# Norms of latent keys and queries: the squares are added on VectorE, and TensorE multiplies one sum by ones

## The chip, the cores and the metric

The kernel runs on one core of a Trainium2 chip. The metric is the device time of one execution in microseconds (us), as the median of several runs. The core has TensorE (PE in the profile), VectorE (DVE), ScalarE (ACT), GpSimd (POOL) and SyncE (SP, which issues DMAs). Each engine works through its own list in order; semaphores hold one back until another has come far enough.

## What is computed

One step of a hybrid decoder layer: half a SwiGLU network, latent attention beside a convolution module, cross attention into a memory, and a second half network. The change lies in the projection between the first network and the attention. Cut to that:

```
def rmsnorm(x, g):
    return x * rsqrt(mean(x * x, axis=-1) + EPS) * g
z = rmsnorm(x, mix_norm) @ w_in
cq, ckv, kr, uc = split(z, [384, 640, 672])       # queries, keys, rope keys, convolution
q = rmsnorm(cq, q_norm) @ w_q_up
c_kv = rmsnorm(ckv, kv_norm)
a, gt = split(uc, 2); u = a * sigmoid(gt)
```

There are 1056 tokens (1024 of the prompt, 8 x 4 of the decoding requests). The two norms that matter are those of `cq` (384 wide) and `ckv` (256 wide).

## The kernel before

Activations lie transposed: features on the 128 partitions, tokens along the row. The 1056 tokens are cut into three tiles of 352 (`NTT` = 3, `TT` = 352). So `ckv` is 2 planes of 128 features and `cq` 3 planes, each in three tiles, all in the buffer `z`.

A sum over features crosses partitions, so TensorE makes it: a matmul with a 128 x 128 matrix of ones puts the sum of a plane's squares on every partition. A norm (class `Norm`, `kv_n` for keys and `q_n` for queries) takes these steps for each tile tt: ScalarE squares plane k into one of three slots of `sq_mix` (`squares`, L631); TensorE multiplies each plane's squares by `ones` and accumulates in PSUM bank 6 or 7 (`sum`, L654); ScalarE takes the root (`root`, L638), VectorE the reciprocal (`recip`, L677), and VectorE scales the planes (`scaled`, L684). With three slots for 6 or 9 squares, a square waits (semaphore `norm_sums`) until the matmul that read its slot is done.

These steps are laid by hand between products with `w_in`. The last stretch of that projection makes the convolution's values and gates: for j = 0 to 3, first the values (s = 0), then the gates (s = 1), each for three tiles. One tile is here called a unit; unit n = 6j + 3s + tt has 24 matmuls (8 planes, three each: high by high L421, low by high L424, high by low L425) and fills one bank. After unit n TensorE calls `between(n)`. VectorE takes each unit out of PSUM (`conv_values` L3672, `conv_gates` L3678), ScalarE makes the sigmoid of the gates (L3263), and VectorE multiplies values by it (L3683). GpSimd splits the next weights in high and low (a CAST, L2429, and a subtraction, L2435) as soon as TensorE has begun the unit group before them, that is, at units 6, 9, 12 and so on.

Hand-written order before: `between(5)` sums key tiles 0 and 1 (4 matmuls), `between(6)` key tile 2 (2), `between(8)` query tiles 0 and 1 (6), `between(9)` query tile 2 (3). VectorE's list is: values of j = 0, the rotated keys (L3693 to L3697, ending in `kr_f`), gates of j = 0, key reciprocals and scaling, values of j = 1, two query reciprocals, gates of j = 1, the rest of the query norm. ScalarE's list is: key squares, roots 0 and 1, sigmoids of j = 0, root 2, query squares, and so on. Unit 9 and the two after it need only the gates of j = 0 taken out of their banks.

Of the kernel before, what the change touches and what calls it, by code (L numbers as in the profile page):

```python
# [20 lines left out]
ALU = mybir.AluOpType  # L21
# [33 lines left out]
NTT = 3  # L55
# [110 lines left out]
def hybrid_layer(nc, a, o):  # L166

    ctx = ExitStack()
    with ctx:
# [44 lines left out]
        ones = const[:, C_ONES:C_ONES + P]  # L214
# [178 lines left out]
        ps = ctx.enter_context(nc.psum_tensor("ps", [P, 8, 512], F32))  # L393
# [80 lines left out]
        steps = Steps(nc.vector, chain)  # L474
# [65 lines left out]
        sel4 = const[QK_NOPE:QK, C_SEL:C_SEL + P]  # L540
        fold = const[:, C_FOLD:C_FOLD + P]
        ident_r = const[QK_NOPE:QK, C_IDENT + QK_NOPE:C_IDENT + QK]
        un_done = sem("un_done")
        uy_f = uy[:, :, :].rearrange("p a b -> p (a b)")
        cw_f = conv_w[:, :, :].rearrange("p a b -> p (a b)")
        q_rows = q_lat[:, :, :, :, :].rearrange("p k b h t -> p k b (h t)")
# [47 lines left out]


        norm_ends = [0, 0, 0]

        class Norm:
            s_sq, s_ms, s_rt, s_rs, s_xn, s_hi, s_lo = (
# [41 lines left out]
            def highs(self, act):  # L641
                for tt, k in self.split_order:
                    c0, w = self.tiles[tt]
                    act.wait_ge(self.s_xn, self.of + tt * self.n + k + 1)
                    act.activation(self.hi(k, c0, w), self.src(k, c0, w), ACT.Copy).then_inc(self.s_hi, 1)

            def sum(self, pe, tt):
                w = self.tiles[tt][1]
                if tt >= 2:
                    pe.wait_ge(self.s_rt, self.ot + tt - 1)  # L650
                for k in range(self.n):
                    i = tt * self.n + k
                    pe.wait_ge(self.s_sq, self.of + i + 1)
                    pe.matmul(ps[:, 6 + tt % 2, 0:w], ones, self.nt["sq"][:, i % 3, 0:w],  # L654
                              start=(k == 0), stop=(k == self.n - 1)).then_inc(self.s_ms, 1)

            def lows(self, pool):
                for i, (tt, k) in enumerate(self.split_order[:self.lows_here]):
# [1549 lines left out]
        def xq(k):  # L2208
# [285 lines left out]
        def _(pe):  # L2494
# [126 lines left out]
            def between(n):  # L2621


                if n == 0:
                    pe.wait_ge(table_in, 32)
                    keys_turned_rope(0)
                    keys_turned_rope(1)
                elif n == 3:
                    keys_turned_rope(2)
                elif n == 5:  # L2630
                    pe.wait_ge(kr_done, NTT)
                    kv_n.sum(pe, 0)
                    kv_n.sum(pe, 1)
                elif n == 6:
                    kv_n.sum(pe, 2)
                elif n == 8:
                    pe.wait_ge(kv_n.s_rt, kv_n.ot + NTT)
                    q_n.sum(pe, 0)
                    q_n.sum(pe, 1)
                elif n == 9:  # L2640
                    q_n.sum(pe, 2)
                elif 12 <= n <= 12 + QT:
                    kv_turned(n - 12)
                elif n == 21:
                    pe.wait_ge(kvt_act, 2 * QT)
                    pe.matmul(ps[0:QK_ROPE, 7, 0:NS], sel, kr_f[QK_NOPE:QK, SEQ:T], start=True, stop=True).then_inc(krs_mm[0], 1)
                elif n >= 22:
                    state_turned(n - 22)
# [31 lines left out]
            for k in range(4):  # L2680
                mm = pe.transpose(ps[0:PAST, 6, k * P:(k + 1) * P], uy[:, 1 + k, SEQ:SEQ + PAST], ident)
            mm.then_inc(cs_mmx[0], 1)
            pe.wait_ge(un_done, 4)
            for k in range(4):
                mm = pe.transpose(ps[0:NS, 7, k * P:(k + 1) * P], u_new[:, k, :], ident)
            mm.then_inc(cs_mmx[0], 1)
# [224 lines left out]
            for i in range(3, TURNS):  # L2911
# [3 lines left out]
                      start=True, stop=True).then_inc(ql_mm, 1)  # L2915
# [679 lines left out]
        def _(dve):  # L3595
# [4 lines left out]
            for q in range(4):  # L3600
                for n, i in enumerate(X_OF_WINDOW[q]):
                    c0, w = TOK[i]
# [68 lines left out]
                    for u, cut in conv_input(j, tt):  # L3671
                        dve.tensor_tensor(u, cut(ps), cut(rs), ALU.mult).then_inc(z_dve, 1)  # L3672

            def conv_gates(j):
                for tt in range(NTT):
                    dve.wait_ge(z_mm, 6 * NTT + 2 * NTT * j + NTT + tt + 1)
                    dve.wait_ge(u_mul, 4 * j + (1, 2, 4)[tt])
                    dve.tensor_tensor(sig_t[:, tt, :], ps[:, NTT + tt, 0:TT], rs[:, tt, :], ALU.mult).then_inc(gate_rs, 1)  # L3678
                dve.wait_ge(z_dve, Z_IN + 4 * (j + 1))
                for tt in range(NTT):  # L3680
                    dve.wait_ge(u_sig, NTT * j + tt + NTT + 1)
                    for u, cut in conv_input(j, tt):
                        dve.tensor_tensor(u, u, cut(sig_t), ALU.mult).then_inc(u_mul, 1)  # L3683
# [5 lines left out]
            for tt, (c0, w) in enumerate(TILES):  # L3689
# [5 lines left out]
                steps.mark(dve.tensor_tensor(x, x, cos[:, c0:c0 + w], ALU.mult))  # L3695
                steps.wait()
                dve.tensor_tensor(kr_f[QK_NOPE:QK, c0:c0 + w], x, rope_t[QK_NOPE:QK, 0:w], ALU.add).then_inc(kr_done, 1)  # L3697
            conv_gates(0)
            for tt in range(2):
                kv_n.recip(dve, tt)  # L3700
            kv_n.scaled(dve, 0)
# [2 lines left out]
            kv_n.scaled(dve, 2)  # L3704
            conv_values(1)
            for tt in range(2):
                q_n.recip(dve, tt)
            conv_gates(1)
            q_n.scaled(dve, 0)
            q_n.recip(dve, 2)  # L3710
# [25 lines left out]
            dve.wait_ge(un_done, 4)  # L3736
# [405 lines left out]
```

## Time and profile before

| quantity | value |
| --- | --- |
| median of 3 runs | 2472.63 us (2468.5 to 2476.36) |
| span of the profiled execution | 2466.4 us; no time of its own is listed beside the span |
| PE busy | 2405.5 us, 98% of the span |
| DVE busy | 1453.1 us, 59% |
| ACT, POOL busy | 953.6 us (39%), 1128.7 us (46%) |

The span runs from the first to the last instruction of one profiled execution. The timeline has one row for each run of like instructions: start in us from the span's start, duration of the whole run in us, engine, line, operation, output<-inputs, shapes, how many, and in brackets how long the engine sat idle before it and who ended that. Matmuls overlap in the pipeline, so the distance between two starts, not a duration, is what one costs. A row of windows gives a stretch, then for PE, PEld, DVE, ACT and POOL the busy time and number of instructions, then the granted TensorE clock (1.00 is 2.4 GHz, 0.50 is 1.2 GHz), the DMA share and GB/s.

### The profile page before, as it was taken

The page shows a single profiled execution, that of the slowest core. Times are in us where ns is not written, and L with a number is a line of the kernel's source. Part 1 is how long each engine was busy: PE and PEld are TensorE (multiplying, and loading weights), DVE is VectorE, ACT ScalarE, POOL GpSimd, SP SyncE. Part 2 cuts the span into 40 slices and gives each one's busy share as a digit, 9 for nine tenths or more (in the row PEclk, how much of TensorE's full clock was granted, in tenths as well). Part 3 has the DMA queues.
Part 4 walks back from the last instruction along what each step waited for, and adds up shares of the span by engine and source line. Part 5 has one row for each costly group of instructions (what it writes and reads, how often), then busy time and mean ns, then how long its engine had stood idle before and what let it go on. Part 6 is the DMA issues. An engine that isn't in the chain of part 4 may idle for free.

```text
span 2466.4 us, 48314 instructions
## 1 busy us (share of the span) xinstructions
PE 2405.5 (98%) x18463; PEld 2254.4 (91%) x18463; DVE 1453.1 (59%) x2659; ACT 953.6 (39%) x2018; POOL 1128.7 (46%) x821
## 2 busy tenths in 40 slices
PE   7999999999999999999999999999999999999998
PEld 7999999999999988666777999889999999999998
DVE  6644545467883647765777771443764444456786
ACT  7323333343341335555543330342532333334335
POOL 2657777787823250002120222012375777777771
PEclk9999999999999999999999999999999999999999
DMA  4112323254333122006564311431111232325432
GB/s 126 35 52 91 104 90 104 91 170 149 113 102 88 43 74 74 1 1 265 188 226 131 137 44 61 146 125 47 44 41 55 82 112 82 113 82 179 149 104 79
DMA packets 191279, 246.57 MB, mean 100 GB/s; under 512 B 9768, under 2 KB 152457, under 8 KB 186262
## 3 DMA queue, kind: packets, MB, share of 16 engines
q1 hardware_dynamic: 187007, 205.11, 26.7%
q0 software_dynamic: 3584, 37.75, 3.9%
q8 instruction: 101, 1.65, 0.3%
q10 hardware_dynamic: 543, 1.69, 0.2%
q14 instruction: 44, 0.36, 0.0%
HBM read 197.93 MB, written 42.80 MB: 98 GB/s over the span
## 4 chain that ended last, share of the span: by engine, by line
PE 57%; ACT 3%; DVE 2%; issue 1%; POOL 0%; ACTq 0%; DVEq 0%
PE ps L1428 6%; PE ps L1423 6%; PE ps L1427 5%; PE ps L424 4%; PE ps L425 4%; PE ps L421 4%; PE ps L1530 2%; PE ps L1534 2%; PE ps L1533 2%; PE ps L2770 2%; PE ps L2740 2%; PE ps L2785 1%; PE ps L2752 1%; PE ps L2881 1%; PE ps L3094 1%; PE ps L2961 1%
## 5 line engine op out<-in xcount | busy, mean ns | idle before, releaser
L1423 PE MATMUL ps<-op_hi_S,home_hi 128*128 128x264 f32 x1280 | 364.2, 285 | 0.0
L1428 PE MATMUL ps<-op_hi_S,home_lo 128*128 128x264 f32 x1280 | 364.0, 284 | 0.0
L1427 PE MATMUL ps<-op_lo_S,home_hi 128*128 128x264 f32 x1280 | 363.6, 284 | 0.0
L1821 DVE TENSOR_TENSOR ps<-st_copy,ps 128x264 f32<-128x264 f32 x196 | 85.6, 437 | 333.5 <-PE ps L1428 294.2
L1423 PE MATMUL ps<-op_hi_A,home_hi 128*128 128x264 f32 x960 | 273.4, 285 | 0.0
L1427 PE MATMUL ps<-op_lo_A,home_hi 128*128 128x264 f32 x960 | 272.9, 284 | 0.0
L1428 PE MATMUL ps<-op_hi_A,home_lo 128*128 128x264 f32 x960 | 272.8, 284 | 0.0
L2429 POOL CAST w_hi<-w_raw 128x1024 fp32r<-128x1024 f32 x40 | 42.0, 1049 | 491.1 <-PE ps L421 162.1
L1958 POOL TENSOR_TENSOR home_lo<-home_v,home_hi 128x512 fp32r<-128x512 f32 x160 | 212.3, 1337 | 73.7 <-ACT home_hi L1550 73.7
L1428 PEld LDWEIGHTS ps<-op_hi_S,home_lo 128*128 128x128 f32 x1280 | 240.9, 188 | 0.0
L1427 PEld LDWEIGHTS ps<-op_lo_S,home_hi 128*128 128x128 f32 x1280 | 240.9, 188 | 0.0
L1423 PEld LDWEIGHTS ps<-op_hi_S,home_hi 128*128 128x128 f32 x1280 | 240.5, 188 | 0.0
L421 PE MATMUL ps<-h_hi,w_hi 128*128 128x352 f32 x696 | 228.9, 329 | 5.5 <-DVEq L3618 2.9
L1530 PE MATMUL ps<-g_hi,home_hi 128*128 128x264 f32 x768 | 221.4, 288 | 5.5 <-DVE x_res L1899 5.5
L424 PE MATMUL ps<-h_lo,w_hi 128*128 128x352 f32 x696 | 224.7, 323 | 0.0
L425 PE MATMUL ps<-h_hi,w_lo 128*128 128x352 f32 x696 | 224.5, 323 | 0.0
L1958 POOL TENSOR_TENSOR home_lo<-f_raw,home_hi 128x512 fp32r<-128x512 f32 x120 | 156.2, 1316 | 139.5 <-ACT home_hi L1550 139.5
L1533 PE MATMUL ps<-g_lo,home_hi 128*128 128x264 f32 x768 | 219.0, 285 | 0.0
L1534 PE MATMUL ps<-g_hi,home_lo 128*128 128x264 f32 x768 | 218.6, 285 | 0.0
L1899 DVE SCALAR_TENSOR_TENSOR x_res<-ps,x_res 128x264 f32<-128x264 f32 x448 | 173.9, 424 | 50.0 <-PE ps L1534 47.8
L1428 PEld LDWEIGHTS ps<-op_hi_A,home_lo 128*128 128x128 f32 x960 | 180.9, 188 | 0.0
L1427 PEld LDWEIGHTS ps<-op_lo_A,home_hi 128*128 128x128 f32 x960 | 180.9, 188 | 0.0
(438 smaller groups left out, 6513.0 us busy)
## 6 DMA issues: line engine op xcount, KB each, us to landing
g_v<-g_keep SPq DMA_DIRECT2D x56, 528.0 KB, 3.7
f_raw<-in_ffn_w_gate SPq DMA_DIRECT2D x44, 512.0 KB, 4.0
f_raw<-in_ffn_w_up SPq DMA_DIRECT2D x44, 512.0 KB, 4.0
g_keep<-st SPq DMA_DIRECT2D x16, 1320.0 KB, 6.0
f_raw<-in_ffn_w_down SPq DMA_DIRECT2D x28, 512.0 KB, 4.2
g_keep<-st SPq DMA_DIRECT2D x16, 528.0 KB, 2.7
span_raw<-in_ffn_w_down SPq DMA_DIRECT2D x16, 512.0 KB, 5.4
ring<-in_cache_mem_k SPq DMA_DIRECT2D x16, 512.0 KB, 4.0
```

The costliest lines, as they stand in the source:

```text
L421: mm = pe.matmul(out, w_hi[:, slot, c0:c0 + m], hi, start=start, stop=False)
L424: pe.matmul(out, w_hi[:, slot, c0:c0 + m], lo, start=False, stop=False)
L425: return pe.matmul(out, w_lo[:, slot, c0:c0 + m], hi, start=False, stop=stop)
L1423: mm = pe.matmul(out, w, xhi[:, k, q], start=self.STARTS[unit] and k == 0, stop=False, skip_group_check=True)
L1427: pe.matmul(out, w, xlo[:, k, q], start=False, stop=False, skip_group_check=True)
L1428: mm = pe.matmul(out, lo, xhi[:, k, q], start=False, stop=self.STOPS[unit] and k == KH - 1, skip_group_check=True)
L1530: mm = pe.matmul(out, whi, xhi, start=(p in self.SPAN_STARTS and i == 0), stop=False, skip_group_check=True)
L1533: pe.matmul(out, whi, xlo, start=False, stop=False, skip_group_check=True)
L1534: mm = pe.matmul(out, wlo, xhi, start=False, stop=(p in self.SPAN_STOPS and i == 1), skip_group_check=True)
L1821: dve.tensor_tensor(out, a, b, op).then_inc(self.evicted, 1)
L1899: dve.scalar_tensor_tensor(out=x, in0=ps[:, self.SPAN_BANKS[j], 0:QW], scalar=0.5, in1=x, op0=ALU.mult, op1=ALU.add).then_inc(self.added, 1)
L1958: pool.tensor_tensor(home_lo[h][:, :], src[:, :], home_hi[h][:, :].bitcast(F32), ALU.subtract).then_inc(self.low[0], 1)
```

## The change

For each tile of each norm VectorE adds the planes of squares into the first plane's slot (`planes_added`), and TensorE multiplies only that sum by ones: 1 matmul for a tile instead of 2 or 3. The semaphore `un_done` is used for this too, so later waits on it are raised by 6. The matmul of key tile 2 moves from after unit 6 to after unit 7, the query tiles 0 and 1 from after unit 8 to after unit 9, and query tile 2 from after unit 9 to after unit 10. The additions stand in VectorE's list as the diff shows.

```
--- before.py
+++ after.py
@@ -540,7 +540,6 @@
         sel4 = const[QK_NOPE:QK, C_SEL:C_SEL + P]
         fold = const[:, C_FOLD:C_FOLD + P]
         ident_r = const[QK_NOPE:QK, C_IDENT + QK_NOPE:C_IDENT + QK]
-        un_done = sem("un_done")
         uy_f = uy[:, :, :].rearrange("p a b -> p (a b)")
         cw_f = conv_w[:, :, :].rearrange("p a b -> p (a b)")
         q_rows = q_lat[:, :, :, :, :].rearrange("p k b h t -> p k b (h t)")
@@ -594,6 +593,7 @@
 
 
         norm_ends = [0, 0, 0]
+        un_done = sem("planes_added_and_un_done")
 
         class Norm:
             s_sq, s_ms, s_rt, s_rs, s_xn, s_hi, s_lo = (
@@ -644,15 +644,27 @@
                     act.wait_ge(self.s_xn, self.of + tt * self.n + k + 1)
                     act.activation(self.hi(k, c0, w), self.src(k, c0, w), ACT.Copy).then_inc(self.s_hi, 1)
 
+            def planes_added(self, dve, tt):
+                w = self.tiles[tt][1]
+                first = self.nt["sq"][:, tt * self.n % 3, 0:w]
+                for k in range(1, self.n):
+                    i = tt * self.n + k
+                    dve.wait_ge(self.s_sq, self.of + i + 1)
+                    if k > 1:
+                        steps.wait()
+                    add = dve.tensor_tensor(first, first, self.nt["sq"][:, i % 3, 0:w], ALU.add)
+                    if k < self.n - 1:
+                        steps.mark(add)
+                    else:
+                        add.then_inc(un_done, 1)
+
             def sum(self, pe, tt):
                 w = self.tiles[tt][1]
                 if tt >= 2:
                     pe.wait_ge(self.s_rt, self.ot + tt - 1)
-                for k in range(self.n):
-                    i = tt * self.n + k
-                    pe.wait_ge(self.s_sq, self.of + i + 1)
-                    pe.matmul(ps[:, 6 + tt % 2, 0:w], ones, self.nt["sq"][:, i % 3, 0:w],
-                              start=(k == 0), stop=(k == self.n - 1)).then_inc(self.s_ms, 1)
+                pe.wait_ge(un_done, self.ot + tt + 1 - NORMS_BEFORE)
+                pe.matmul(ps[:, 6 + tt % 2, 0:w], ones, self.nt["sq"][:, tt * self.n % 3, 0:w], start=True,
+                          stop=True).then_inc(self.s_ms, self.n)
 
             def lows(self, pool):
                 for i, (tt, k) in enumerate(self.split_order[:self.lows_here]):
@@ -2214,6 +2226,7 @@
         Z_IN = 2 * NTT + 5 * NTT + 4
         rope_w_gained = sem("rope_weights_gained")
         z_dve, z_mm, gate_rs = sem("z_dve"), sem("z_mm"), sem("conv_gate_scaled")
+        NORMS_BEFORE = norm_ends[1]
         kv_n = Norm(2, KV_LORA, G_KV, TILES, nt_mix, lambda k, c0, w: z[:, 3 + k, c0:c0 + w],
                     lambda k, c0, w: ckv_hi[:, k, c0:c0 + w], lambda k, c0, w: ckv_lo[:, k, c0:c0 + w], False, False)
 
@@ -2631,13 +2644,13 @@
                     pe.wait_ge(kr_done, NTT)
                     kv_n.sum(pe, 0)
                     kv_n.sum(pe, 1)
-                elif n == 6:
+                elif n == 7:
                     kv_n.sum(pe, 2)
-                elif n == 8:
+                elif n == 9:
                     pe.wait_ge(kv_n.s_rt, kv_n.ot + NTT)
                     q_n.sum(pe, 0)
                     q_n.sum(pe, 1)
-                elif n == 9:
+                elif n == 10:
                     q_n.sum(pe, 2)
                 elif 12 <= n <= 12 + QT:
                     kv_turned(n - 12)
@@ -2680,7 +2693,7 @@
             for k in range(4):
                 mm = pe.transpose(ps[0:PAST, 6, k * P:(k + 1) * P], uy[:, 1 + k, SEQ:SEQ + PAST], ident)
             mm.then_inc(cs_mmx[0], 1)
-            pe.wait_ge(un_done, 4)
+            pe.wait_ge(un_done, 2 * NTT + 4)
             for k in range(4):
                 mm = pe.transpose(ps[0:NS, 7, k * P:(k + 1) * P], u_new[:, k, :], ident)
             mm.then_inc(cs_mmx[0], 1)
@@ -3671,12 +3684,14 @@
                     for u, cut in conv_input(j, tt):
                         dve.tensor_tensor(u, cut(ps), cut(rs), ALU.mult).then_inc(z_dve, 1)
 
-            def conv_gates(j):
+            def conv_gates(j, meanwhile=None):
                 for tt in range(NTT):
                     dve.wait_ge(z_mm, 6 * NTT + 2 * NTT * j + NTT + tt + 1)
                     dve.wait_ge(u_mul, 4 * j + (1, 2, 4)[tt])
                     dve.tensor_tensor(sig_t[:, tt, :], ps[:, NTT + tt, 0:TT], rs[:, tt, :], ALU.mult).then_inc(gate_rs, 1)
                 dve.wait_ge(z_dve, Z_IN + 4 * (j + 1))
+                if meanwhile:
+                    meanwhile()
                 for tt in range(NTT):
                     dve.wait_ge(u_sig, NTT * j + tt + NTT + 1)
                     for u, cut in conv_input(j, tt):
@@ -3695,7 +3710,9 @@
                 steps.mark(dve.tensor_tensor(x, x, cos[:, c0:c0 + w], ALU.mult))
                 steps.wait()
                 dve.tensor_tensor(kr_f[QK_NOPE:QK, c0:c0 + w], x, rope_t[QK_NOPE:QK, 0:w], ALU.add).then_inc(kr_done, 1)
-            conv_gates(0)
+            kv_n.planes_added(dve, 0)
+            kv_n.planes_added(dve, 1)
+            conv_gates(0, lambda: kv_n.planes_added(dve, 2))
             for tt in range(2):
                 kv_n.recip(dve, tt)
             kv_n.scaled(dve, 0)
@@ -3704,7 +3721,10 @@
             kv_n.scaled(dve, 2)
             conv_values(1)
             for tt in range(2):
-                q_n.recip(dve, tt)
+                q_n.planes_added(dve, tt)
+            q_n.recip(dve, 0)
+            q_n.planes_added(dve, 2)
+            q_n.recip(dve, 1)
             conv_gates(1)
             q_n.scaled(dve, 0)
             q_n.recip(dve, 2)
@@ -3733,7 +3753,7 @@
                 dve.tensor_copy(u_new[:, k, :].rearrange("p (b w) -> p b w", b=DEC_BATCH), new).then_inc(un_done, 1)
 
             dve.wait_ge(st_dve, 8)
-            dve.wait_ge(un_done, 4)
+            dve.wait_ge(un_done, 2 * NTT + 4)
             dve.wait_ge(z_mm, 14 * NTT)
             dve.wait_ge(pages_in, 16 * HALF_PAGES)
             dve.tensor_scalar(rows[:, :], pages[:, :], float(ROWS), const[:, C_ROW:C_ROW + 1], ALU.mult,
```

VectorE's list, from the last rotated keys to the scaling of key tile 2, in the program before (`sq_mix` holds squares, `rt_mix` roots, `rs_mix` reciprocals, `sig_t` gates, `uy` values, `z` the planes; in brackets what is waited for):

```order
L3697 TENSOR_TENSOR kr_f<-z,rope_t 32x352 [waits dve_chain]
L3678 TENSOR_TENSOR sig_t<-ps,rs_block 128x352 [waits u_mul,z_mm] x3
L3683 TENSOR_TENSOR uy<-uy,sig_t 128x352 [waits u_sig,z_dve]
```

The same place in the changed program:

```order
L3712 TENSOR_TENSOR kr_f<-z,rope_t 32x352 [waits dve_chain]
L655 TENSOR_TENSOR sq_mix<-sq_mix 128x352 [waits norm_squares] x2
L3691 TENSOR_TENSOR sig_t<-ps,rs_block 128x352 [waits u_mul,z_mm] x3
L655 TENSOR_TENSOR sq_mix<-sq_mix 128x352 [waits norm_squares,z_dve]
L3698 TENSOR_TENSOR uy<-uy,sig_t 128x352 [waits u_sig] x2
```

The additions for key tiles 0 and 1 now stand ahead of the three gates of j = 0, and that of tile 2 between the gates and their products.

VectorE's list behind the values of j = 1, in the changed program:

```order
L3685 TENSOR_TENSOR uy<-ps,rs_block 128x8x4
L655 TENSOR_TENSOR sq_mix<-sq_mix 128x352 [waits norm_squares]
L655 TENSOR_TENSOR sq_mix<-sq_mix 128x352 [waits dve_chain,norm_squares]
L655 TENSOR_TENSOR sq_mix<-sq_mix 128x352 [waits norm_squares]
L655 TENSOR_TENSOR sq_mix<-sq_mix 128x352 [waits dve_chain,norm_squares]
L689 RECIPROCAL rs_mix<-rt_mix 128x352 [waits norm_roots,norm_scaled]
L655 TENSOR_TENSOR sq_mix<-sq_mix 128x352 [waits norm_squares]
L655 TENSOR_TENSOR sq_mix<-sq_mix 128x352 [waits dve_chain,norm_squares]
L689 RECIPROCAL rs_mix<-rt_mix 128x352 [waits norm_roots,norm_scaled]
L3691 TENSOR_TENSOR sig_t<-ps,rs_block 128x352 [waits u_mul,z_mm] x3
```

Before, the two reciprocals stood there alone; now two additions for each query tile stand ahead of them and between them.

TensorE's list after unit 9, in the changed program, where before three matmuls of query tile 2 stood:

```order
L425 MATMUL ps<-h_hi,w_lo 128x352
L666 MATMUL ps<-sq_mix,const 128x352 [waits planes_added_and_un_done,norm_roots]
L666 MATMUL ps<-sq_mix,const 128x352 [waits planes_added_and_un_done]
L421 MATMUL ps<-h_hi,w_hi 128x352 [waits conv_gate_scaled]
```

The two matmuls of query tiles 0 and 1 stand side by side, each behind a wait for VectorE.

## Rows read from the trace of the kernel before

**Rows 1.** The page: span, and busy time of each engine.

```profile
span 2466.4 us, 48314 instructions
...
PE 2405.5 (98%) x18463; PEld 2254.4 (91%) x18463; DVE 1453.1 (59%) x2659; ACT 953.6 (39%) x2018; POOL 1128.7 (46%) x821
```

**Rows 2.** Windows, 820 to 840 us.

```profile
820.00:840.00 20.00, 20.00 (x112) 18.20 (x111) 17.81 (x19) 10.72 (x19) 6.79 (x4) 1.00 0.11 27
```

**Rows 3.** Timeline of PE: matmuls by ones, and the second product after them.

```profile
817.09 2.53 PE L654 MATMUL ps<-sq_mix,const 128*128 128x352 f32 x8
...
819.62 0.32 PE L424 MATMUL ps<-h_lo,w_hi 128*128 128x352 f32 x1
...
832.18 3.71 PE L654 MATMUL ps<-sq_mix,const 128*128 128x352 f32 x12
...
835.89 0.32 PE L424 MATMUL ps<-h_lo,w_hi 128*128 128x352 f32 x1
...
839.57 1.94 PE L654 MATMUL ps<-sq_mix,const 128*128 128x352 f32 x6
...
841.50 0.32 PE L424 MATMUL ps<-h_lo,w_hi 128*128 128x352 f32 x1
```

**Rows 4.** Timeline of DVE, 820 to 846 us.

```profile
822.15 2.60 DVE L3683 TENSOR_TENSOR uy<-uy,sig_t 128x352 f32<-128x352 f32 x4 [4.34 <-ACT sig_t L3263]
824.67 4.55 DVE L677 RECIPROCAL rs_mix<-rt_mix 128x352 f32<-128x352 f32 x2
...
830.16 2.35 DVE L677 RECIPROCAL rs_mix<-rt_mix 128x352 f32<-128x352 f32 x1
832.43 1.98 DVE L684 SCALAR_TENSOR_TENSOR z<-z,gains,rs_mix 128x352 f32<-128x352 f32 x4
...
834.32 1.44 DVE L3672 TENSOR_TENSOR uy<-ps,rs_block 128x352 f32<-128x352 f32 x4
...
845.38 0.53 DVE L3678 TENSOR_TENSOR sig_t<-ps,rs_block 128x352 f32<-128x352 f32 x1 [4.76 <-PE ps L425]
```

**Rows 5.** Timeline of ACT, 816 to 825 us.

```profile
817.88 0.50 ACT L631 ACTIVATE sq_mix<-z 128x352 f32<-128x352 f32 x1 [24.41 <-PE ps L654]
...
821.55 1.27 ACT L3263 ACTIVATE sig_t<-sig_t 128x352 f32<-128x352 f32 x3
```

**Rows 6.** Timeline of DVE and PE, 805 to 810 us.

```profile
805.87 2.60 DVE L3697 TENSOR_TENSOR kr_f<-z,rope_t 32x352 f32<-32x352 f32 x1
808.61 0.75 PE L2598 MATMUL ps<-z,const 32*32 32x352 f32 x2 [0.66 <-DVE kr_f L3697]
```

**Rows 7.** Timeline of POOL, 832 to 840 us.

```profile
836.19 1.04 POOL L2429 CAST w_hi<-w_raw 128x1024 fp32r<-128x1024 f32 x1 [12.76 <-PE ps L421]
837.31 2.40 POOL L2435 TENSOR_TENSOR w_lo<-w_raw,w_hi 128x1024 fp32r<-128x1024 f32 x1
```

**Rows 8.** Timeline, 850 to 853 us; then lines L776, L744: ns min/median/max.

```profile
850.58 2.56 POOL L2435 TENSOR_TENSOR w_lo<-w_raw,w_hi 128x1024 fp32r<-128x1024 f32 x1
...
850.80 2.73 DVE L3683 TENSOR_TENSOR uy<-uy,sig_t 128x352 f32<-128x352 f32 x1
...
L776 DVE SCALAR_TENSOR_TENSOR h_lo<-x_res,gains,h_hi x36: 571/577/2721, 704.7 to 1440.0; 128x352 fp32r<-128x352 f32 x36
...
L744 DVE TENSOR_TENSOR acc_cross<-acc_cross,sq_cross x24: 510/518/2726, 1418.5 to 1459.9; 128x352 f32<-128x352 f32 x24
```

**Rows 9.** Timeline of PE at two waits, and the windows behind each.

```profile
543.08 0.40 PE L1530 MATMUL ps<-g_hi,home_hi 128*128 128x264 f32 x1 [2.77 <-DVE x_res L1899]
...
544.50:547.90 3.40, 3.40 (x18) 3.40 (x17) 2.03 (x4) 2.13 (x4) 3.40 (x4) 0.50 0.00 0
548.00:551.40 3.40, 3.40 (x30) 3.40 (x29) 3.40 (x10) 2.05 (x3) 3.40 (x3) 1.00 0.80 235
...
726.75 0.41 PE L421 MATMUL ps<-h_hi,w_hi 128*128 128x352 f32 x1 [2.91 <-DVEq L3618]
...
726.80:730.20 3.40, 3.40 (x22) 3.40 (x22) 3.40 (x3) 1.58 (x4) 2.84 (x2) 1.00 0.78 213
```

More of the change, by code:

```diff
@@ L542, in hybrid_layer @@
         ident_r = const[QK_NOPE:QK, C_IDENT + QK_NOPE:C_IDENT + QK]
-        un_done = sem("un_done")
         uy_f = uy[:, :, :].rearrange("p a b -> p (a b)")
@@ L596, in hybrid_layer @@
         norm_ends = [0, 0, 0]
+        un_done = sem("planes_added_and_un_done")
         class Norm:
@@ L645, in highs, with planes_added @@
                     act.activation(self.hi(k, c0, w), self.src(k, c0, w), ACT.Copy).then_inc(self.s_hi, 1)
+            def planes_added(self, dve, tt):
+                w = self.tiles[tt][1]
+                first = self.nt["sq"][:, tt * self.n % 3, 0:w]
+                for k in range(1, self.n):
+                    i = tt * self.n + k
+                    dve.wait_ge(self.s_sq, self.of + i + 1)
+                    if k > 1:
+                        steps.wait()
+                    add = dve.tensor_tensor(first, first, self.nt["sq"][:, i % 3, 0:w], ALU.add)
+                    if k < self.n - 1:
+                        steps.mark(add)
+                    else:
+                        add.then_inc(un_done, 1)
             def sum(self, pe, tt):
@@ L650, in sum @@
                     pe.wait_ge(self.s_rt, self.ot + tt - 1)
[L651 to L655, printed above, removed]
+                pe.wait_ge(un_done, self.ot + tt + 1 - NORMS_BEFORE)
+                pe.matmul(ps[:, 6 + tt % 2, 0:w], ones, self.nt["sq"][:, tt * self.n % 3, 0:w], start=True,
+                          stop=True).then_inc(self.s_ms, self.n)
             def lows(self, pool):
@@ L2216, in hybrid_layer @@
         z_dve, z_mm, gate_rs = sem("z_dve"), sem("z_mm"), sem("conv_gate_scaled")
+        NORMS_BEFORE = norm_ends[1]
         kv_n = Norm(2, KV_LORA, G_KV, TILES, nt_mix, lambda k, c0, w: z[:, 3 + k, c0:c0 + w],
@@ L2633, in between @@
                     kv_n.sum(pe, 1)
-                elif n == 6:
+                elif n == 7:
                     kv_n.sum(pe, 2)
-                elif n == 8:
+                elif n == 9:
                     pe.wait_ge(kv_n.s_rt, kv_n.ot + NTT)
@@ L2639, in between @@
                     q_n.sum(pe, 1)
-                elif n == 9:
+                elif n == 10:
                     q_n.sum(pe, 2)
@@ L2682, in _ @@
             mm.then_inc(cs_mmx[0], 1)
-            pe.wait_ge(un_done, 4)
+            pe.wait_ge(un_done, 2 * NTT + 4)
             for k in range(4):
@@ L3672, in conv_values, with conv_gates @@
                         dve.tensor_tensor(u, cut(ps), cut(rs), ALU.mult).then_inc(z_dve, 1)
-            def conv_gates(j):
+            def conv_gates(j, meanwhile=None):
                 for tt in range(NTT):
@@ L3679, in conv_gates @@
                 dve.wait_ge(z_dve, Z_IN + 4 * (j + 1))
+                if meanwhile:
+                    meanwhile()
                 for tt in range(NTT):
@@ L3697, in _ @@
                 dve.tensor_tensor(kr_f[QK_NOPE:QK, c0:c0 + w], x, rope_t[QK_NOPE:QK, 0:w], ALU.add).then_inc(kr_done, 1)
-            conv_gates(0)
+            kv_n.planes_added(dve, 0)
+            kv_n.planes_added(dve, 1)
+            conv_gates(0, lambda: kv_n.planes_added(dve, 2))
             for tt in range(2):
@@ L3706, in _ @@
             for tt in range(2):
-                q_n.recip(dve, tt)
+                q_n.planes_added(dve, tt)
+            q_n.recip(dve, 0)
+            q_n.planes_added(dve, 2)
+            q_n.recip(dve, 1)
             conv_gates(1)
@@ L3735, in _ @@
             dve.wait_ge(st_dve, 8)
-            dve.wait_ge(un_done, 4)
+            dve.wait_ge(un_done, 2 * NTT + 4)
             dve.wait_ge(z_mm, 14 * NTT)
```

## The prediction

> **What bounds the kernel now.** The page comes first: of a span of 2466.4 us TensorE is busy 2405.5 us, 98%, and no other engine is over 59% [rows 1]. The windows come next: in the stretch of the change, 820 to 840 us, TensorE is busy 20.00 of 20.00 us at the granted clock 1.00, while VectorE is busy 17.81 us [rows 2]. So TensorE bounds the stretch, each matmul taken off it is worth its full slot, and each wait put into it costs its full length. But VectorE has about 2 us to spare there, and its list matters as soon as TensorE waits for it. The timelines tell the rest. On TensorE the four groups of matmuls by ones stand between products with no idle time [rows 3]. VectorE works from 822.15 to about 840.6 us without a pause and then sits idle for 4.76 us until unit 10 ends [rows 4]. The reader is to see there that VectorE is behind TensorE at the time of units 7 to 9 and ahead of it again from unit 10 on.
>
> **What is removed.** The second product after a group shows what the group cost, because products stand at a steady distance. From 835.89 to 839.57 us there are 23 products, so one takes 0.160 us and a unit of 24 takes 3.84 us [rows 3]. The group at 832.18 holds 6 matmuls (12 passes in the trace); the second product behind it starts 3.71 us later, and without the group it would start 0.16 us later, so it cost 3.55 us, 0.59 each. The group at 817.09 gives (2.53 - 0.16) / 4 = 0.59, that at 839.57 gives (1.93 - 0.16) / 3 = 0.59 [rows 3]. Of 15 such matmuls 9 go: **-5.3 us**, all on TensorE. This is the gain if nothing waits.
>
> **After unit 5.** Now key tiles 0 and 1 are added by VectorE. The addition for tile 0 stands where VectorE is free (its gates come later) and its squares lie ready: it costs TensorE nothing. The addition for tile 1 needs square 3, and square 3 needs the slot that the matmul of tile 0 reads. Before, TensorE had the other matmuls of tiles 0 and 1 to do meanwhile. Now it waits: the matmul of tile 0 starts at 817.09 as before, square 3 runs from 817.88 to 818.38 [rows 5]. ScalarE to VectorE takes 0.10 us (the first of three sigmoids from 821.55, 0.50 long, then VectorE at 822.15) [rows 4, 5]. An addition of this shape takes 0.52 us [rows 8]. VectorE to TensorE takes 0.14 us (805.87 + 2.60 = 808.47, then 808.61) [rows 6]. So the matmul of tile 1 starts at 818.38 + 0.10 + 0.52 + 0.14 = 819.14 instead of 817.09 + 0.59 = 817.68: **+1.5 us**. Behind the waiting addition VectorE's three gates of j = 0 are queued; unit 9, which needs them taken, is ten microseconds off, so this costs TensorE nothing. Unit 6 then starts at 819.73, where it started at 817.09 + 2.37 = 819.46 before.
>
> VectorE's long run is pushed back a little: the gates come after the addition, square 5 waits for the late matmul, and the sigmoids follow it. I take 0.5 us late for everything from 822.15 on; the bounds are 0.3 (unit 6's own lateness) and 0.8 (that and one addition in the way).
>
> **Units 6 to 9.** TensorE gets ahead: units 6 and 7 end at 819.73 + 7.68 = 827.41, the matmul of key tile 2 (added by then) takes 0.59, unit 8 ends at 831.84 and unit 9 at 835.68. Before, unit 9 began at 832.18 + 3.55 = 835.73, so TensorE is 3.9 us early there and VectorE 0.5 us late. Next to be late are the additions for the query tiles, which stand behind the values of j = 1. If VectorE's operations kept their durations, these values would be done at 835.8 + 0.5 = 836.3 (834.32 + 1.44) [rows 4], two additions with their hand-over 1.1 us later, and TensorE would start at 837.5: a wait of 1.8 us.
>
> They don't keep them, I think. GpSimd starts to split the next weights as soon as unit 9 begins: its CAST stood 0.46 us behind that start (836.19), its subtraction ran from 837.31 for 2.40 us [rows 7]. Then VectorE was at two reciprocals [rows 4]. Now it is at the scaling of key tiles 1 and 2. While GpSimd subtracts from 850.58 to 853.14, a VectorE operation of the same kind, both inputs in SBUF, takes 2.73 us and ends 0.39 behind GpSimd's; additions into a sum take 0.518 us at the median and up to 2.726, a scaling with a tensor input 0.577 and up to 2.721 [rows 8]. So CAST at 831.84 + 0.46 = 832.30 to 833.34, subtraction 833.42 to about 835.9. The second reciprocal row ended at 832.51 and ends at 833.0 now; the first scaling is held until 833.34 + 0.4 = 833.8, the second until 835.9 + 0.4 = 836.3, and two more take 0.5 each [rows 4]: 837.3. The values take 1.4 (834.32 to 835.76): 838.7, the additions 1.1: 839.8, TensorE starts at 839.9: a wait of **+4.2 us** behind unit 9.
>
> The Trainium skill (SBUF — State Buffer, section "SBUF: two separate sides") says that VectorE with two SBUF inputs and GpSimd take turns on one pair of ports, held for the whole instruction. Rows 8 agree, with 2.73 us beside GpSimd's subtraction. The rule speaks against the change: by it the wait behind unit 9 is 4.2 us, and without it 1.8 us.
>
> Then query tile 1: the matmul of tile 0 starts at 839.9, its three squares can start 0.79 later (817.88 behind 817.09) and take 1.27 like the three sigmoids [rows 3, 5], so they end at 841.96. The second addition starts 0.10 later and takes 0.52, TensorE 0.14 later: 842.7. The matmul of tile 0 alone would have ended its slot at 840.5: **+2.2 us**. Square 3 before had the same tie, but four more matmuls of 0.59 us covered it. The last query tile is summed after unit 10, 3.84 us later. Behind the additions VectorE has a reciprocal (2.3 us [rows 4]), then the additions for it: 842.6 + 2.3 + 1.1 = 846.0, and TensorE needs it at 842.7 + 0.59 + 3.84 = 847.1. It is covered by 1 us. Behind that the second reciprocal and the gates of j = 1 fill the 4.76 us in which VectorE was idle [rows 4]; the last gate comes after unit 11 as before, and all that follows keeps its distance to TensorE.
>
> **The clock.** TensorE would do one matmul in some 7 us. After a wait of 2.77 us at 543.08 the granted clock was 0.50 in 544.50 to 547.90, with 18 matmuls where the next 3.40 us had 30 at 1.00: (30 - 18) / 30 x 3.4 = 1.4 us lost. After a wait of 2.91 us at 726.75 it stayed at 1.00 [rows 9]. A longer pair of waits is more likely than not to bring such a fall, part of it inside the second wait: I take **+1.2 us**, with 0 and 2.8 (two such stretches) as bounds.
>
> The Trainium skill (TensorE: Matmul & The Clock Gate, section "The HAM clock gate") says that TensorE's clock falls to 1.2 GHz after it has been idle and comes back after sustained work. The trace bears it out for the wait of 2.77 us and not for that of 2.91 us [rows 9]. By the rule the sum has the fall in it for certain, and without it the sum is 2.6 us.
>
> **The sum** against the profiled span: -5.3 + 1.5 + 4.2 + 2.2 + 1.2 = **+3.8 us**, 2470.2 us. The span of before is 6.2 us under the median of the three runs, so the median would be 2472.6 + 3.8 = **2476.4 us**, 0.15% slower. The three runs before lie within 7.9 us, so some 0.3% (7.4 us) is what can be told from no change.
>
> **Rivals.**
> 1. VectorE isn't held by GpSimd there (another moment, or the first to come keeps the ports). For it: that both must meet within 1 us of each other rests on my 0.5 us and on unit 9's start; against it: GpSimd's two operations last 3.5 us together, and VectorE is at two-input operations all that time. Time: 3.8 - 2.4 = +1.4, and without a fall of the clock +0.2: 2472.8 to 2474.
> 2. TensorE's waits are covered, so the gain comes through: -5.3, 2467.3 us; even with the wait after unit 5 it is -3.8, 2468.8. For it: the matmuls are later by a unit each. Against it: the ties of square to slot to addition lie within one group, and no unit stands between the two query matmuls.
> 3. Slower beyond 0.3%: the clock. TensorE waits, works at 0.50, and is found idle again at the next wait, so several stretches at the low level follow, each 1.4 us. From 2.6 us without the clock it takes four of them to pass 7.4: +8.2, 2480.8 us. For it: three groups of waits follow each other; against it: between unit 5 and unit 9, and after unit 10, TensorE has long dense work, and the one fall in rows 9 was over by 548.00.
> 4. The change doesn't do what it says: an addition for query tile 2 or the gates come too late and TensorE waits after unit 10 too. It is covered by 1 us in my sum; another meeting with GpSimd (2.2 us) would make +1.2: 2477.6. It stays in my range.
>
> **Chances.** My forecast (+2 to +6) has 0.60, rival 1 0.18, rival 2 0.10, rival 3 0.08, rival 4 0.04. All but rival 3 lie within 0.3% by themselves; with the spread of the runs I give faster 0.03, same 0.86, slower 0.11. Unknown prices (refilling TensorE's pipeline behind a wait, 0 to 0.3 each, three times) are bounds upward; downward rival 2. The range that leaves out two in ten, with a spread of the median of some 3 us, is 2469 to 2482 us.
>
> **What would show it.** In the profile after: six matmuls of `sq_mix` instead of 15; TensorE's waits for VectorE's additions, 1.5 us at the second, about 4 and 2 us at the two query ones, none before the third and sixth; the scaling of key tiles beside GpSimd's CAST and subtraction, one of them over 2 us; the clock 0.50 for a stretch near 840 to 847 us; VectorE idle again before the last gate of j = 1. The prediction is wrong if the query matmuls don't wait, if the scaling isn't held, or if something behind unit 12 moves by itself: I count nothing there.

## The result, and the profile after

The changed kernel takes 2480.22 us (median of 8 runs, 2478.63 to 2481.49) against 2472.95 us (8 runs of the kernel before): 7.3 us slower, ratio 1.0030 with a 95% interval of 1.0021 to 1.0038. The prediction was 2476.4 us with a range of 2469 to 2482: the time lies in the range, and the move is almost twice the +3.8 us of the sum.

The page of the changed kernel has a span of 2479.0 us. VectorE is busy 6 us longer than before, TensorE too, though it has nine matmuls less (compare [rows 1]):

```profile
span 2479.0 us, 48292 instructions
...
PE 2411.3 (97%) x18445; PEld 2259.6 (91%) x18445; DVE 1459.1 (59%) x2668; ACT 953.4 (38%) x2018; POOL 1128.9 (46%) x821
```

TensorE's waits in the changed kernel over the whole span, longest in total first (us in total, times, longest): the new one heads the list.

```profile
PE ps L666 <- DVE sq_mix L655: 7.6, 3, 4.1
PE ps L2765 <- ACT p_t L3336: 5.8, 15, 1.0
```

TensorE's timeline at the matmuls by ones, which answers to [rows 3]. All of it stands 0.9 us later by the clock of the span than a like place in the trace of before (unit 5 ends at 817.96 against 817.09), because the first 30 us of this execution were that much longer. Unit 9 ends at 836.56, against 839.57 before and 835.68 in the prediction, which is the same place once the 0.9 us are added:

```profile
817.96 0.75 PE L666 MATMUL ps<-sq_mix,const 128*128 128x352 f32 x2
819.95 0.83 PE L666 MATMUL ps<-sq_mix,const 128*128 128x352 f32 x2 [1.24 <-DVE sq_mix L655]
...
828.29 0.76 PE L666 MATMUL ps<-sq_mix,const 128*128 128x352 f32 x2
...
840.79 1.51 PE L666 MATMUL ps<-sq_mix,const 128*128 128x352 f32 x2 [4.07 <-DVE sq_mix L655]
844.55 1.51 PE L666 MATMUL ps<-sq_mix,const 128*128 128x352 f32 x2 [2.25 <-DVE sq_mix L655]
```

The bracket counts from the end of the matmul before, which overlaps the next slot. From slot to slot the first wait is 819.95 - (817.96 + 0.59) = 1.40 us, and likewise 840.79 - 836.56 = 4.2 us. The third is 844.55 - (840.79 + 0.59) = 3.2 us, of which 0.6 is the slower matmul at the low clock; in the second profile of this kernel, where that matmul ran at full clock, it is 843.12 - (840.03 + 0.59) = 2.5 us. The third matmul (key tile 2, 828.29) has no bracket: it was covered by unit 7. The two passes of a query matmul take 1.51 us together, where those at 819.95, also behind a wait, took 0.83. The windows tell why:

```profile
839.00:849.10 10.10, 6.06 (x16) 4.58 (x17) 6.83 (x11) 4.69 (x9) 0.00 (x0) 0.50 0.14 41
849.30:855.00 5.70, 5.70 (x35) 5.49 (x35) 2.03 (x3) 0.99 (x2) 0.00 (x0) 1.00 0.00 0
```

The granted clock was at its low level, 1.2 GHz, for 10.1 us, from the middle of the wait behind unit 9 until well into unit 10. TensorE worked for 6.06 us of it.

VectorE's timeline of the same stretch, which answers to [rows 4]:

```profile
830.45 0.98 DVE L696 SCALAR_TENSOR_TENSOR z<-z,gains,rs_mix 128x352 f32<-128x352 f32 x2
831.47 2.35 DVE L689 RECIPROCAL rs_mix<-rt_mix 128x352 f32<-128x352 f32 x1
833.73 4.49 DVE L696 SCALAR_TENSOR_TENSOR z<-z,gains,rs_mix 128x352 f32<-128x352 f32 x4
838.14 1.44 DVE L3685 TENSOR_TENSOR uy<-ps,rs_block 128x352 f32<-128x352 f32 x4
839.50 1.14 DVE L655 TENSOR_TENSOR sq_mix<-sq_mix 128x352 f32<-128x352 f32 x2
843.25 1.15 DVE L655 TENSOR_TENSOR sq_mix<-sq_mix 128x352 f32<-128x352 f32 x2 [2.61 <-ACT sq_mix L631]
```

And GpSimd's, which answers to [rows 7], with ScalarE's squares of query tile 1:

```profile
833.18 1.04 POOL L2442 CAST w_hi<-w_raw 128x1024 fp32r<-128x1024 f32 x1 [8.44 <-PE ps L421]
834.29 2.55 POOL L2448 TENSOR_TENSOR w_lo<-w_raw,w_hi 128x1024 fp32r<-128x1024 f32 x1
...
842.34 1.27 ACT L631 ACTIVATE sq_mix<-z 128x352 f32<-128x352 f32 x3 [10.93 <-PE ps L666]
```

Four scalings took 1.98 us before and take 4.49 now. They stand in 833.73 to 838.22, GpSimd's two operations in 833.18 to 836.84. The values behind them take 1.44 us as before, with GpSimd idle in both traces, and the additions for query tile 0 end at 840.64, 0.15 us ahead of TensorE. VectorE's last row and ScalarE's are the tie of the pair: VectorE sits idle for 2.61 us, until ScalarE has squared the first planes of tile 1, and ScalarE had waited for the matmul of tile 0.

### The profile page after: what moved, and what is told of

The parts are those of the page before. It is cut to its first block, busy times and chain, and to the rows that moved or that the text cites. A ratio compares the mean times of both kernels' runs of the same rounds, so it can differ in the third digit from the quotient of the medians.

```text
span 2479.0 us, 48292 instructions
## 1 busy us (share of the span) xinstructions
PE 2411.3 (97%) x18445; PEld 2259.6 (91%) x18445; DVE 1459.1 (59%) x2668; ACT 953.4 (38%) x2018; POOL 1128.9 (46%) x821
## 4 chain that ended last, share of the span: by engine, by line
PE 62%; ACT 3%; DVE 2%; issue 1%; POOL 0%; ACTq 0%; DVEq 0%
PE ps L1440 6%; PE ps L1435 6%; PE ps L1439 5%; PE ps L421 5%; PE ps L424 5%; PE ps L425 5%; PE ps L1542 2%; PE ps L1546 2%; PE ps L1545 2%; PE ps L2783 2%; PE ps L2753 2%; PE ps L2798 1%; PE ps L2765 1%; PE ps L2894 1%; PE ps L3107 1%; PE ps L2974 1%
```

## The experiments

Theory A: the loss is made in the stretch. The matmuls saved (-5.3 us) are outweighed by three waits, one of which is long because GpSimd holds up VectorE's scaling, and by the low clock behind them. Rivals: VectorE is late by its own list; the low clock has nothing to do with the waits; the loss is an accident of low-clock stretches elsewhere in the span (theory B), or such stretches come with the mere shift of all that follows (theory C).

As a measure of the stretch I take the time from the first matmul of the rotated keys' unit (786.50 us in the trace of before) to the first transposition of the convolution's states behind unit 22 (896.91). It is 110.40 us before, 116.16 in the profile of the changed kernel and 115.61 in a second profile of it. Each stretch is read from one profile, so what hangs on the length of the low clock can differ by half a microsecond. All times "against before" are medians, against runs of the kernel before taken beside them.

| kernel | stretch, us | median against before, us | ratio, 95% interval |
| --- | --- | --- | --- |
| changed, again | 115.61 | 2479.63 - 2472.93 = +6.7 | 1.0031 (1.0019 to 1.0043) |
| filler | 113.32 | 2476.50 - 2472.93 = +3.6 | 1.0018 (1.0009 to 1.0026) |
| pool_late | 113.29 | 2475.74 - 2472.93 = +2.8 | 1.0013 (1.0004 to 1.0022) |
| pair_apart | 113.15 | 2476.85 - 2472.93 = +3.9 | 1.0023 (1.0014 to 1.0032) |
| keys_only | 110.06 | 2474.39 - 2472.79 = +1.6 | 1.0005 (0.9996 to 1.0014) |
| queries_only | 116.67 | 2480.81 - 2472.79 = +8.0 | 1.0035 (1.0022 to 1.0049) |
| all_apart | 106.11 | 2470.10 - 2472.79 = -2.7 | 0.9991 (0.9982 to 1.0001) |
| pair_and_pool | 109.00 | 2472.78 - 2472.79 = 0.0 | 1.0001 (0.9992 to 1.0010) |
| shift_12 | 112.32 | 2474.99 - 2473.24 = +1.8 | 1.0006 (0.9997 to 1.0015) |
| shift_36 | 116.11 | 2478.28 - 2473.24 = +5.0 | 1.0019 (1.0010 to 1.0028) |
| apart_and_pool | 106.65 | 2469.08 - 2473.24 = -4.2 | 0.9987 (0.9978 to 0.9996) |

**The changed kernel again.** No edit.

> The changed kernel once more, as the measure for the other three. If the loss is made where the waits are (theory A), the profile has again three waits for the additions of squares, near 1.2, 4.1 and 2.2 us, and a low clock right behind them; the time is about 7 us over the kernel before. If a good part of the loss is an accident of where low-clock stretches fall elsewhere (theory B), their places differ between two profiles of this kernel and the time too, by 3 us or more.

The waits came out as 1.24, 4.07 and 2.25 us again, to the hundredth. Behind them:

```profile
841.10:847.90 6.80, 4.78 (x14) 4.31 (x15) 5.53 (x6) 4.50 (x9) 0.00 (x0) 0.50 0.00 1
```

Here the clock was low for 6.8 us, not 10.1, and the stretch 0.55 us shorter. It began in the second wait, where in the first profile it had begun in the first one. So the waits are fixed by the program, and the length of the low clock isn't. The two medians, 2480.22 and 2479.63 us, lie 0.6 us apart, where theory B wanted 3 or more.

The mean granted clock of the runs points the same way: 0.9913 over the six runs here, 0.9936 over the 29 of the kernel before beside them. That is an estimated 0.0023 x 2478 / 0.5 = 11 us more at the low level in a run, and the stretch has 6.8 to 10.1 of them.

**Filler: TensorE works while it would wait.**

```
 q_n (after unit 9):
+    filler(6, 24)      # 24 matmuls w_hi x h_hi, 128x352, start and stop
     q_n.sum(pe, 0)
+    filler(7, 12)
     q_n.sum(pe, 1)
```

> The changed kernel with 24 products of no use ahead of the matmul of query tile 0 and 12 ahead of that of tile 1 (their results are overwritten), 3.84 and 1.92 us of TensorE's time, which should fit into its waits of 4.1 and 2.2 us. Theory A (the waits lower the clock, and the low clock costs about 3 us behind them): the clock stays 1.00 from 838 to 850 us, the waits in the profile shrink to under 0.5 us each, and the time is 2.5 to 3.5 us under the changed kernel. Rival (the low clock there is none of the waits' doing, or costs nothing because VectorE bounds): no gain, or a loss of what doesn't fit.

Windows and waits of this kernel:

```profile
838.00:852.00 14.00, 13.44 (x78) 12.28 (x77) 10.97 (x17) 5.63 (x11) 0.00 (x0) 1.00 0.16 39
...
841.94 0.83 PE L666 MATMUL ps<-sq_mix,const 128*128 128x352 f32 x2 [0.22 <-DVE sq_mix L655]
845.02 0.83 PE L666 MATMUL ps<-sq_mix,const 128*128 128x352 f32 x2 [0.34 <-DVE sq_mix L655]
```

36 matmuls more, and the stretch is 2.3 to 2.8 us shorter (115.61 or 116.16 against 113.32), the median 3.1 us lower, though these twelve runs spread over 10 us. The matmul of query tile 0 starts 22.83 us after that of key tile 0 in this kernel and in the changed one, so the filling took up idle time and delayed nothing. The clock stays at 1.00, and the two passes take 0.83 us instead of 1.51. That is the price of the low clock, shown by itself, and TensorE's idleness brought it. What is left, 113.32 - 110.40 = +2.9 us, is waits less matmuls.

**pool_late: GpSimd's split held back.**

```
-with pool.Fori(U_WIN // 2, U_KV // 2) as m:
+with pool.Fori(U_WIN // 2, U_WIN // 2 + 5) as m:
+    split(m, 0)
+    split(m, 1)
+pool.wait_ge(un_done, NTT + 2)
+with pool.Fori(U_WIN // 2 + 5, U_KV // 2) as m:
     split(m, 0)
     split(m, 1)
```

> The changed kernel, but GpSimd splits the weights of the values of j = 2 only after query tiles 0 and 1 are added. Theory A (VectorE's scaling is held up by GpSimd): the scalings of key tiles take 0.57 us each, the wait behind unit 9 falls from 4.1 to about 1.7 us, the one behind it stays 2.2, the split is done some 3 us before unit 12 needs it; the time falls by 2.4 us, more if the shorter pair of waits lowers the clock for a shorter time (to 4). Rival (VectorE is late by its own list): the wait stays 4 us and the time the same.

The same four scalings, and the wait behind unit 9:

```profile
836.46 1.97 DVE L696 SCALAR_TENSOR_TENSOR z<-z,gains,rs_mix 128x352 f32<-128x352 f32 x4
...
841.00 0.83 PE L666 MATMUL ps<-sq_mix,const 128*128 128x352 f32 x2 [1.54 <-DVE sq_mix L655]
844.08 1.51 PE L666 MATMUL ps<-sq_mix,const 128*128 128x352 f32 x2 [2.25 <-DVE sq_mix L655]
...
842.50:849.30 6.80, 5.22 (x16) 4.75 (x17) 5.96 (x6) 4.07 (x8) 3.42 (x2) 0.50 0.04 3
```

The scalings are back at 1.97 us and the wait at 1.54: 2.5 us less, with nothing changed in VectorE's list. The median fell by 3.9 us against the changed kernel. The low clock came all the same, 6.8 us long: the second wait of 2.25 us sufficed with the first.

**pair_apart: a unit between the query matmuls.**

```
# shortened: one line for each branch
-elif n == 9: q_n.sum(pe, 0); q_n.sum(pe, 1)
-elif n == 10: q_n.sum(pe, 2)
+elif n == 9: q_n.sum(pe, 0)
+elif n == 10: q_n.sum(pe, 1)
+elif n == 11: q_n.sum(pe, 2)
```

> The changed kernel with the matmul of query tile 1 after unit 10 and that of tile 2 after unit 11. Theory A: the wait behind unit 9 stays 4.1 us, the second (2.2 us) is gone since square, slot and addition now have a unit of 3.84 us; the low clock is shorter (one stretch of 3.4 us or two instead of three, 1.4 us of loss each); the time falls by 3.5 to 5 us. Rival (what is taken away here comes back at unit 12, where the root of query tile 2 is needed): a gain under 1 us and a new wait behind unit 12.

```profile
839.91 1.51 PE L666 MATMUL ps<-sq_mix,const 128*128 128x352 f32 x2 [4.07 <-DVE sq_mix L655]
846.76 0.75 PE L666 MATMUL ps<-sq_mix,const 128*128 128x352 f32 x2
...
838.10:844.90 6.80, 4.99 (x15) 4.52 (x16) 3.98 (x8) 1.71 (x4) 0.00 (x0) 0.50 0.20 61
```

The second matmul has no wait, the first keeps its 4.07, nothing new stands behind unit 12. The stretch gives 2.5 to 3.0 us and the median 2.8, less than the 3.5 to 5 expected: a single wait of 4.07 us was enough for 6.8 us of low clock, as long as in the second profile of the changed kernel, and half of unit 10 lay in it. What was won is the second wait.

**keys_only and queries_only: each half alone.** In the one, `sum` of the queries is the old loop over planes at the old places, and VectorE's additions for it are gone; in the other, the same for the keys.

> The kernel before with the key norm's half of the change alone: 3 key matmuls instead of 6, the queries as before (one matmul for each plane, after units 8 and 9). Theory A: -1.8 us for three matmuls, +1.2 for the wait after unit 5 and some 0.3 for refilling, no low clock: within 1 us of the kernel before, and from the first sum to the transposing of the states the same length as before to 0.5 us. Rival (VectorE pushed late by the key additions makes TensorE wait later too): over 1 us slower, with a wait at another line.

> The kernel before with the query norm's half alone: 3 query matmuls instead of 9, after units 9, 9 and 10, the keys as before. Theory A: -3.5 us for six matmuls, waits of 3.5 to 4.5 and 2.2 us, and 2 to 3 us of low clock: +5 us in the stretch, the whole loss of the change. The wait of 1.2 us after unit 5 is gone, and the matmuls of the keys are back. Rival (the two halves need each other for the loss, as VectorE is pushed late by the key additions): a wait behind unit 9 under 2.5 us and a time within 2 us of before.

keys_only has the one wait of 1.24 us and a stretch of 110.06: the three matmuls saved pay for it, and 0.3 us is left. Its median is 1.6 us above before, more than the 1 us expected, with an interval that includes no change; TensorE has no new wait at another line, which the rival wanted. queries_only has waits of 3.72 and 2.25 us, clock 0.50 for 10.2 us, and a stretch of 116.67, +6.3 us where +5 was expected:

```profile
PE ps L673 <- DVE sq_mix L655: 6.0, 2, 3.7
...
840.80:851.00 10.20, 7.32 (x20) 5.84 (x21) 7.03 (x8) 4.70 (x9) 0.00 (x0) 0.50 0.06 19
```

The halves add up: -0.3 + 6.3 = +5.9 against +5.2 and +5.8 of the whole. The loss is the query norm's. The key half adds only 0.35 us to its first wait (4.07 against 3.72), which is VectorE's lateness handed on.

**all_apart: a unit between any two sums of one norm.**

```
# shortened: one line for each branch
+elif n == 4: pe.wait_ge(kr_done, NTT); kv_n.sum(pe, 0)
-elif n == 5: pe.wait_ge(kr_done, NTT); kv_n.sum(pe, 0); kv_n.sum(pe, 1)
+elif n == 5: kv_n.sum(pe, 1)
 elif n == 7: kv_n.sum(pe, 2)                 # queries after 9, 10, 11
...
 kv_n.recip(dve, 2)
+q_n.planes_added(dve, 0)
 kv_n.scaled(dve, 1)
 kv_n.scaled(dve, 2)
 conv_values(1)
-for tt in range(2):
-    q_n.planes_added(dve, tt)
+q_n.planes_added(dve, 1)                     # tiles 0 and 1 no longer together
 q_n.recip(dve, 0)
```

> The changed kernel with a unit between any two sums of a norm: keys after units 4, 5 and 7, queries after 9, 10 and 11; VectorE adds query tile 0 before it scales key tiles 1 and 2, and tile 1 after the values of j = 1. Theory A: no wait after unit 5, one under 1.2 us behind unit 9 (the addition may meet GpSimd), none behind 10 and 11, clock 1.00: the saving of 5.3 us comes through but for 1 us, so 4 us under the kernel before and some 11 under the changed one. Rival (a new wait behind units 11 or 12, where root and scaling now come late): a wait there of 1 us or more and no gain over before.

```profile
835.68 0.83 PE L666 MATMUL ps<-sq_mix,const 128*128 128x352 f32 x2 [0.66 <-DVE sq_mix L655]
...
820.00:850.00 30.00, 29.34 (x176) 27.78 (x175) 28.54 (x32) 14.41 (x27) 10.20 (x6) 1.00 0.14 36
```

One wait of 0.66 us is left at the sums, the clock stays at 1.00, and the stretch is 4.3 us shorter than before, 9.5 to 10 shorter than in the changed kernel. The median is 2.7 us under before, with an interval that just touches no change. In the stretch the saving was there all along.

**pair_and_pool: both single repairs.**

> The changed kernel with both single repairs: query matmuls after units 9, 10 and 11, and GpSimd's split held back until query tile 0 is added. Theory A: waits of 1.2 us after unit 5 and 1.5 behind unit 9 alone, no low clock there: -5.3 + 1.2 + 1.5 + 0.4 = 2.2 us under the kernel before in the stretch. Rival (the low clock behind unit 9 comes from something else than the waits): low clock again, and no gain over before.

Waits of 1.24, 1.56 and 0.22 us and clock 1.00 from 838 to 850. Stretch 109.00, 1.4 us under before (2.2 expected: the waits are 0.16 longer from slot to slot, and the third was not foreseen). The median is that of before. pool_late and pair_apart each kept a low clock of 6.8 us; together they have none.

**shift_12 and shift_36: more work, no wait.** The kernel before, with useless matmuls after unit 10.

> The kernel before with 12 products of no use after unit 10 (12 x 0.16 = 1.9 us), into a bank that nobody reads: no wait, no change of order, all that follows 1.9 us later. Theory A (what lies outside the stretch answers for nothing in the median): +1.9 us. Theory C (a shift alone changes how many waits elsewhere are followed by a low clock): another median, by 1 us or more.

> The kernel before with 36 products of no use after unit 10 (36 x 0.16 = 5.8 us, about what the changed kernel loses in the stretch, but with TensorE at work). Theory A: +5.8 us. Theory C: some 7 to 7.5 us, as the changed kernel has, since what follows stands as it does there.

The stretches grew by 1.92 and 5.71 us, the medians by 1.8 and 5.0. Less 12 and 36 matmuls of 0.16 us they are 110.40 and 110.35 us, so the 110.40 us of before stands in three profiles. A shift alone costs what it is; that it changes the rest of the span (theory C) is not borne out by the medians. The profiles show why single executions mislead here: the clock is also low for some microseconds near 970, 1467 and 2276 us in both profiles of the changed kernel and in that of shift_36, and in those of before and shift_12 it isn't. Over all runs shift_36 has no lower clock than the kernel before beside it (0.9934 against 0.9931).

**apart_and_pool: the last wait taken away.** all_apart with GpSimd's split held until query tile 0 is added.

> The kernel with all sums a unit apart, and GpSimd's split held back until query tile 0 is added. Theory A: the addition of query tile 0 takes 0.52 us twice instead of 3.5 us for the two, the wait of 0.66 us behind unit 9 is gone, TensorE waits at no sum, and from the rotated keys' unit to the states it takes 105.4 us, against 106.1 with all sums apart and 110.4 before: 0.7 us less than that kernel, 5 us under before in the stretch.

VectorE and GpSimd in this kernel:

```profile
833.41 1.09 DVE L655 TENSOR_TENSOR sq_mix<-sq_mix 128x352 f32<-128x352 f32 x2
834.42 4.99 DVE L696 SCALAR_TENSOR_TENSOR z<-z,gains,rs_mix 128x352 f32<-128x352 f32 x4
...
834.86 1.04 POOL L2442 CAST w_hi<-w_raw 128x1024 fp32r<-128x1024 f32 x1 [10.46 <-DVE sq_mix L655]
835.98 2.54 POOL L2448 TENSOR_TENSOR w_lo<-w_raw,w_hi 128x1024 fp32r<-128x1024 f32 x1
...
PE ps L666 <- DVE sq_mix L655: 1.2, 1, 1.2
```

A miss. The two additions take 1.09 us as expected and the wait behind unit 9 is gone, but GpSimd, released by just these additions, now runs beside the scalings (4.99 us for four), the additions for tile 1 come that much later, and TensorE waits 1.15 us behind unit 10. Stretch 106.65 instead of 105.4. The median, 4.2 us under before, is the lowest of all, and the only one whose interval lies under 1, but it is not told apart from all_apart, whose stretch is the shorter.

## Why the prediction was right, point by point

- **What is removed, -5.3 us:** all_apart shows it: 4.3 us shorter with one wait of 0.66 us (0.8 from slot to slot) left, 5.1 together.
- **After unit 5, +1.5 us:** 1.40 from slot to slot. keys_only shows that this wait eats the key half's saving of 1.8 us.
- **Behind unit 9, +4.2 us:** 4.2 from slot to slot, in three profiles the same. That GpSimd's operations make it long is shown by pool_late (4.07 to 1.54 by moving them alone). Rival 1 had 1.8.
- **Query tile 1, +2.2 us:** 2.5 at full clock. pair_apart shows the tie: a unit between the two, and it is gone.
- **Covered places** (key tile 2, query tile 2, unit 12): no waits there in any profile of the changed kernel.
- **The clock, +1.2 us:** the mechanism was right and the term mis-sized. The filler measured 2.3 to 2.8 us, the upper end of my bounds of 0 and 2.8. I had priced one stretch of 3.4 us, the length seen behind a wait of 2.77 us [rows 9]; it was 6.8 us in one profile and 10.1 in the other. This is the step that failed. It wasn't the pair alone: pair_apart, with a single wait of 4.07 us, has 6.8 us as well. What sets the length beyond that is not shown. The rule of the Trainium skill (TensorE: Matmul & The Clock Gate, section "The HAM clock gate"), that the clock falls after TensorE has been idle, spoke for the fall, and the trace agrees: it came in both profiles of the changed kernel.
- **The sum, +3.8 us:** the stretch measured +5.2 and +5.8. With 2.3 to 2.8 for the clock, my own terms give 4.9 to 5.4, and with the waits as measured (1.4, 4.2, 2.5) they give 5.1 to 5.6. The sum was 1.4 to 2.0 us short in the stretch, most of it the clock.
- **The rest, +1.5 to 2 us:** the median is 7.3 us (6.7 the second time) above before, the stretch only 5.2 to 5.8. The interval of the ratio reaches from 5.2 to 9.4 us, so this may be no difference at all. It is no effect of the shift (shift_36: +5.0 for 5.71). Some of it may be low clock elsewhere, as the runs had an estimated 11 us more of it and the stretch 6.8 to 10.1. It stays open.
- **The base:** I took the 6.2 us between the span of before and the median as what lies around a span. The runs with both numbers show 1.8 (2480.76 against a span of 2479.0). The rest was luck of that execution, the quickest of the eight, with a mean granted clock of 0.996, where the 83 runs of this kernel beside the experiments have 0.993 on average. It did no harm, as the sum is a difference; but comparing the two spans, 2479.0 - 2466.4 = 12.6 us, would mislead by 5 us.

The chance of 0.60 stood on +2 to +6 us. The stretch, at 5.2 to 5.8, lies in it; the medians, at +7.3 and +6.7, don't, and the time stayed in the range only because that allowed for the spread of the runs. What rivals 1, 2 and 4 needed (a shorter wait behind unit 9, no waits, one more after unit 10) didn't come. Rival 3 was right in part: two or three stretches of low clock in a row, though one behind the other and not the four that it wanted. I had given it 0.08.

## What to carry to other kernels

Replacing matmuls on the busiest engine by cheaper work elsewhere pays only where that work is done before the matmul is due: look for ties (a slot that the matmul frees, an operation that refills it, an addition, the next matmul) and put a unit of other work into each. When an engine gets ahead, it releases others earlier too, and they may meet: here TensorE's lead of four microseconds moved GpSimd's split from beside VectorE's reciprocals to beside its scalings. A wait of some microseconds on TensorE can cost more than its length, as the clock comes back late: here 2.3 to 2.8 us on top of waits of 4.07 and 2.25 us, and nothing on top of 1.24 and 1.56. Work of no use in place of the long waits was cheaper than the waits.

## What the runs showed of the hardware

- Each in one profile: a wait of 4.07 us with no other beside it (pair_apart) brought 6.8 us at 1.2 GHz, two waits of 1.54 and 2.25 with one matmul between them (pool_late) 6.8 us, waits of 4.07 and 2.25 brought 6.8 and 10.1 us in two profiles of one program, and waits of 3.72 and 2.25 (queries_only) 10.2. Waits of 1.24, 1.56 and 0.22 us (pair_and_pool) brought none.
- VectorE's operations with two inputs in SBUF are held by GpSimd's CAST as well as by its subtraction: four scalings take 1.97 us alone, 4.49, 4.89 and 4.99 beside the two (changed, queries_only, apart_and_pool). The rows of apart_and_pool show them one by one: the second scaling, begun 0.05 us after the CAST (834.86 to 835.90), takes 1.37 us, the third, beside the subtraction, 2.71. This is the rule of the Trainium skill (SBUF — State Buffer, section "SBUF: two separate sides"), and the trace agrees. An operation that reads PSUM wasn't held: in the kernel before, the gates at 893.19 stood beside a GpSimd subtraction with both inputs in SBUF and took 0.50 us.

```profile
834.91 1.37 DVE L696 SCALAR_TENSOR_TENSOR z<-z,gains,rs_mix 128x352 f32<-128x352 f32 x1
836.20 2.71 DVE L696 SCALAR_TENSOR_TENSOR z<-z,gains,rs_mix 128x352 f32<-128x352 f32 x1
...
893.01 0.94 POOL L661 TENSOR_TENSOR ckv_lo<-z,ckv_hi 128x352 fp32r<-128x352 f32 x1
893.19 0.50 DVE L3678 TENSOR_TENSOR sig_t<-ps,rs_block 128x352 f32<-128x352 f32 x1
```

- The runs of the kernel before spread over 9 us, and go with their mean granted clock: of the 83 beside the experiments the 46 at 0.992 and 0.993 took 2474.0 us in the mean, the 12 at 0.995 and 0.996 took 2470.7. Single executions of this program shouldn't be compared.
